# Block-product projections: ScalarE's order of copies, and who rounds the next head's queries and keys

### Which function is being tuned?

```python
def odd_layer(x, norm_g, w_in, b_forget, w_out):
    bsz, l, _ = x.shape
    hn = rmsnorm(x, norm_g)
    proj = hn @ w_in
    cuts = [C_WIDTH, 2 * C_WIDTH, 3 * C_WIDTH, 4 * C_WIDTH]
    q, k, v, z, f_logit = jnp.split(proj, cuts, axis=-1)
    log_f = jax.nn.log_sigmoid((f_logit + b_forget).astype(jnp.float32))
    shp = (bsz, l, C_HEADS, C_HEAD_DIM)
    o = forgetting_attention(q.reshape(shp), k.reshape(shp), v.reshape(shp), log_f)
    o = o * jax.nn.silu(z)
    return x + o @ w_out
```

### What does the change do?

In a unit, ScalarE copies `x5` out ahead of the rounding of block 4, not behind it. The rounding of the next head's queries and keys (two copies of 128x512 in a unit) goes from VectorE to ScalarE, between `c21` of pair 0 and the rounding of block 2 of pair 1; VectorE keeps the two subtractions. At the entry the first head's queries and keys are rounded by ScalarE as well, and their rests are taken earlier; the wait for the mask (`at_const`), the rests of operands "2" and "3" and the store of the decays are placed elsewhere. At the exit the roundings of the mix tiles, of the output projection's weights, `c21` and the gate's activation are in another order, and VectorE's rests of the mix tiles are spread.

```diff
--- before.py
+++ after.py
@@ -1849,12 +1849,13 @@
         decay_loaded = sem("decay_loaded")
         at_const = sem("at_const")
         at_first = sem("at_first")
+        at_round = sem("at_round")
         mixed_stored = sem("mixed_stored")
         mix_loaded = [sem(f"mix_loaded{j}") for j in range(len(MIX_PARTS))]
         bias_loaded = [sem("bias_loaded0"), sem("bias_loaded1")]
         od_pe = Steps(sem("od_pe"), "s vt tp pv")
-        od_act = Steps(sem("od_act"), "vn e0 e1 e2 e3 pt gs")
-        od_dve = Steps(sem("od_dve"), "dc0 dc1 dc2 dc3 diag mx0 mx1 mx2 mx3 vl rec sc0 sc1 sc2 sc3 pl mix qh qc kh kc")
+        od_act = Steps(sem("od_act"), "vn e0 e1 e2 e3 pt qh kh gs")
+        od_dve = Steps(sem("od_dve"), "dc0 dc1 dc2 dc3 diag mx0 mx1 mx2 mx3 vl rec sc0 sc1 sc2 sc3 pl mix qc kc")
 
 
         def half_k(view, token_half):
@@ -1922,9 +1923,8 @@
             steps.mark(subtract(four(s_lo[name], q), four(s_raw[name], q), four(s_hi[name], q).bitcast(F32),
                                 ALU.subtract), f"l{name}{q}")
 
-        def fold_gpsimd(pool, name):
-            for q in range(2):
-                fold_rest(pool, fold_pool, nc.gpsimd.tensor_tensor, name, q)
+        def fold_gpsimd(pool, name, q):
+            fold_rest(pool, fold_pool, nc.gpsimd.tensor_tensor, name, q)
 
         def fold_vector(dve, name, q):
             fold_rest(dve, fold_dve, nc.vector.tensor_tensor, name, q)
@@ -1943,9 +1943,9 @@
         W7_SOURCE = ("11", "11", "11", "22", "12", "21", "11")
         W7_POOL = (0, 3, 4, 5, 6)
         OUT3_RAW = [w7_raw[r] for r in (0, 2, 1, 3)]
-        OUT3_ORDER = (2, 0, 3, 1)
+        OUT3_ORDER = (0, 2, 3, 1)
         out3_loaded = [sem(f"out3_loaded{i}") for i in range(4)]
-        out3_hi = [sem(f"out3_hi{i}") for i in range(4)]
+        out3_hi = sem("out3_hi")
         x1, x5, x2 = (w7_x[:, j, :] for j in range(3))
 
         def w7_buffer(pp, role):
@@ -2020,12 +2020,12 @@
 
             act.wait_ge(out3_loaded[i], 16)
             act.wait_ge(w7_pe, 7 * W7_PAIRS - (1, 0, 3, 2)[i])
-            nc.scalar.activation(w_hi[:, i, :, :], OUT3_RAW[i], ACT.Copy).then_inc(out3_hi[i], 1)
+            nc.scalar.activation(w_hi[:, i, :, :], OUT3_RAW[i], ACT.Copy).then_inc(out3_hi, 1)
 
         def out3_gpsimd(pool):
 
-            for i in OUT3_ORDER:
-                pool.wait_ge(out3_hi[i], 1)
+            for place, i in enumerate(OUT3_ORDER):
+                pool.wait_ge(out3_hi, place + 1)
                 for k0 in (0, HK // 2):
                     part = slice(k0, k0 + HK // 2)
                     last = nc.gpsimd.tensor_tensor(w_lo[:, i, part, :], OUT3_RAW[i][:, part, :],
@@ -2038,9 +2038,9 @@
                 nc.scalar.activation(act_hi[:, ft, :], slots(arena, 26 + ft if ft < 4 else 14 + ft),
                                      ACT.Copy).then_inc(mix_hi, 1)
 
-        def out3_rest(dve):
-
-            for ft in range(HK):
+        def out3_rest(dve, tiles):
+
+            for ft in tiles:
                 dve.wait_ge(mix_hi, KT * 2 + ft + 1)
                 nc.vector.tensor_tensor(act_lo[:, ft, :], slots(arena, 26 + ft if ft < 4 else 14 + ft),
                                         act_hi[:, ft, :].bitcast(F32), ALU.subtract).then_inc(mix_early, 1)
@@ -2176,7 +2176,9 @@
                                                            w_hi[:, slot, part, :].bitcast(F32), ALU.subtract)
                         last.then_inc(w7_lo, 1)
                         if first_pair(u, pp) and i == 0:
-                            fold_gpsimd(pool, "4")
+                            fold_gpsimd(pool, "2", 1)
+                            fold_gpsimd(pool, "4", 0)
+                            fold_gpsimd(pool, "4", 1)
 
             in_twos(pool, unit)
 
@@ -2215,7 +2217,7 @@
                         gemm_two(pe, N_OUT3, 2, k0=k0, k1=k1)
 
                 if isinstance(u, int) and u == 0:
-                    pe.wait_ge(at_first, 4)
+                    pe.wait_ge(at_first, 2)
                 else:
                     V.wait(pe, "kc", u - 1)
                 for b in range(TB):
@@ -2293,8 +2295,8 @@
                 cast(0, 3)
                 out(0, "x1")
                 values(u)
+                out(0, "x5")
                 cast(0, 4)
-                out(0, "x5")
                 cast(0, 5)
                 exps(u)
                 load_decay(u + 1)
@@ -2304,6 +2306,11 @@
                 turned(u)
                 cast(1, 1)
                 out(0, "c21")
+                w7_out.wait(act, "c11", at_pair(u, 0))
+                w7_part.wait(act, "c21", at_pair(u, 0))
+                S.wait(act, "s", u)
+                A.mark(nc.scalar.activation(at_q, at_q_in, ACT.Copy), "qh")
+                A.mark(nc.scalar.activation(at_k, at_k_in, ACT.Copy), "kh")
                 cast(1, 2)
                 cast(1, 3)
                 V.wait(act, "mix", u)
@@ -2316,22 +2323,24 @@
                 cast(1, 6)
                 cast_next(0)
                 if last:
+                    act.wait_ge(w7_pe, at_pair(u, 1) * 7 + 5)
+                    for part in (0, 1):
+                        act.wait_ge(mix_loaded[part], 16)
+                        out3_round(act, range(*MIX_PARTS[part]))
+                    out3_cast(act, 0)
                     out3_cast(act, 2)
+                    act.wait_ge(mix_loaded[2], 16)
+                    out3_round(act, range(4, 5))
+                    out(1, "c21")
+                    out3_round(act, range(5, HK))
                 w7_out.wait(act, "c22", at_pair(u, 1))
                 A.mark(nc.scalar.activation(at_gate, at_gate, ACT.Silu), "gs")
                 cast_next(1)
                 if last:
-                    act.wait_ge(w7_pe, at_pair(u, 1) * 7 + 5)
-                    for (f0, f1), loaded in zip(MIX_PARTS, mix_loaded):
-                        if f1 <= HK:
-                            act.wait_ge(loaded, 16)
-                            out3_round(act, range(f0, f1))
-                        if f1 == 4:
-                            out3_cast(act, 0)
-                            out3_cast(act, 3)
-                out(1, "c21")
-                if last:
+                    out3_cast(act, 3)
                     out3_cast(act, 1)
+                else:
+                    out(1, "c21")
                 A.finish()
 
             def last_unit(u):
@@ -2349,11 +2358,13 @@
 
             evacuated(act, N_ODD + 2, lambda: nc.scalar.activation(at_v_in, ps[:, N_ODD % 2, :], ACT.Copy))
             w7_cast(act, 0, 0, 0, 0)
-            act.wait_ge(decay_stored, 16)
-            load_decay(0)
+            fg.wait(act, "cum", 0)
+            act.dma_start(decays, at_cum[0:ODD_HEADS, :]).then_inc(decay_stored, 16)
             for name in "43":
                 for q in range(2):
                     fold_round(act, name, q)
+            act.wait_ge(decay_stored, 16)
+            load_decay(0)
             w7_cast(act, 0, 0, 0, 1)
             evacuated(act, N_ODD + 3, lambda: nc.scalar.activation(at_gate, ps[:, 1 - N_ODD % 2, :], ACT.Silu))
             unit(0, 0)
@@ -2370,10 +2381,6 @@
 
             def prepare(u, par, pp, name):
                 w7_vector(dve, u, par, pp, name)
-
-            def split(src, hi, lo, done):
-                done(nc.vector.tensor_copy(hi, src), 0)
-                done(tt(lo, src, hi.bitcast(F32), ALU.subtract), 1)
 
             def decayed(u):
                 S.wait(dve, "s", u)
@@ -2421,6 +2428,9 @@
                 decayed(u)
                 prepare(u, par, 0, "T3")
                 prepare(u, par, 0, "l2")
+                if isinstance(u, int) and u == 0:
+                    fold_vector(dve, "3", 0)
+                    fold_vector(dve, "3", 1)
                 largest(u)
                 prepare(u, par, 0, "T4")
                 scaled(u)
@@ -2436,15 +2446,10 @@
                 gated(u, at_gate)
                 prepare(u, par, 1, "T4")
 
-                def done(names):
-                    def mark(ins, j):
-                        V.mark(ins, names[j])
-                        V.wait(dve, names[j], u)
-                    return mark
-
-                w7_part.wait(dve, "c21", at_pair(u, 0))
-                split(at_q_in, at_q, at_q_lo, done(("qh", "qc")))
-                split(at_k_in, at_k, at_k_lo, done(("kh", "kc")))
+                A.wait(dve, "qh", u)
+                V.mark(tt(at_q_lo, at_q_in, at_q.bitcast(F32), ALU.subtract), "qc")
+                A.wait(dve, "kh", u)
+                V.mark(tt(at_k_lo, at_k_in, at_k.bitcast(F32), ALU.subtract), "kc")
                 w7_sum_out(dve, u, 1, "c12")
                 w7_sum_out(dve, u, 1, "c22")
                 if not last:
@@ -2454,18 +2459,9 @@
                     prepare(u + 1, 1 - par, 0, "l1")
                 V.finish()
 
-            dve.wait_ge(evac_act, N_ODD + 1 - ODD_SHIFT)
-            nc.vector.tensor_copy(at_q, at_q_in).then_inc(at_first, 1)
-            dve.wait_ge(at_first, 1)
```

(24 more changed lines are left out.)

### What did one profiled run look like?

How to read it: one execution, slowest core, us unless ns; L and a number is a source line. 1 busy time by engine, 2 the same in 40 slices (tenths; PEclk the granted TensorE clock), 3 DMA queues, 4 the chain that set the end, 5 groups by cost and what they waited for, 6 DMA issues and landing times.

```text
span 2977.4 us, 52806 instructions
## 1 busy us (share of the span) xinstructions
PE 2895.6 (97%) x20478; PEld 2434.5 (82%) x20478; DVE 1646.9 (55%) x2093; ACT 1303.8 (44%) x1777; POOL 1445.8 (49%) x1037
## 2 busy tenths in 40 slices
PE   8999999999999999999999999998999999999898
PEld 6777777777777887777787777887999999999787
DVE  7556565334434118777823353129787877878412
ACT  6433444255655323333334563235455554555422
POOL 1223232433335445766743334446666666666643
PEclk9999999999999999999999999999999999999999
DMA  5111111222223432232242233432222332322433
GB/s 217 59 59 59 57 53 58 90 81 78 70 70 96 157 129 100 89 103 99 94 143 86 92 107 113 149 125 81 104 96 95 102 104 97 108 95 99 149 130 114
DMA packets 98561, 298.17 MB, mean 100 GB/s; under 512 B 10608, under 2 KB 16880, under 8 KB 97408
## 3 DMA queue, kind: packets, MB, share of 16 engines
q1 hardware_dynamic: 71440, 246.12, 24.2%
q10 hardware_dynamic: 26992, 50.22, 5.3%
HBM read 273.45 MB, written 22.84 MB: 100 GB/s over the span
## 4 chain that ended last, share of the span: by engine, by line
PE 57%; POOL 15%; issue 14%; DVE 10%; ACT 1%; DMA 1%; DVEq 0%; POOLq 0%; ACTq 0%; SPq 0%
POOL w_lo L2174 13%; PE ps L338 8%; PE ps L340 8%; PE ps L339 8%; PE ps L1032 4%; PE ps L1034 4%; PE ps L1033 4%; PE ps L1352 3%; PE ps L1354 2%; PE ps L1353 2%; DVE arena L3200 1%; POOL w_lo L3386 1%; PE ps L1417 1%; PE ps L1084 1%; DVE arena L3230 1%
## 5 line engine op out<-in xcount | busy, mean ns | idle before, releaser
L3386 POOL TENSOR_TENSOR w_lo<-raw,w_hi 128x512 fp32r<-128x512 f32 x624 | 842.3, 1372 | 1220.1 <-ACT w_hi L765 1219.0
L338 PE MATMUL ps<-act_hi,w_hi 128*128 128x512 f32 x1232 | 486.2, 395 | 10.3 <-POOL w_lo L3386 4.3
L765 ACT ACTIVATE w_hi<-raw 128x1024 fp32r<-128x1024 f32 x316 | 333.2, 1055 | 352.9 <-PE ps L340 137.2
L340 PE MATMUL ps<-act_lo,w_hi 128*128 128x512 f32 x1232 | 481.2, 391 | 0.0
L339 PE MATMUL ps<-act_hi,w_lo 128*128 128x512 f32 x1232 | 480.8, 390 | 0.0
L2174 POOL TENSOR_TENSOR w_lo<-raw,w_hi 128x512 fp32r<-128x512 f32 x150 | 234.1, 1585 | 138.6 <-ACT w_hi L2097 138.6
L1032 PE MATMUL ps<-act_hi,w_hi 128*128 128x512 f32 x736 | 294.3, 400 | 0.0
L338 PEld LDWEIGHTS ps<-act_hi,w_hi 128*128 128x128 f32 x1232 | 232.0, 188 | 71.5 <-issue 15.2
L1033 PE MATMUL ps<-act_hi,w_lo 128*128 128x512 f32 x736 | 286.9, 390 | 0.0
L1034 PE MATMUL ps<-act_lo,w_hi 128*128 128x512 f32 x736 | 286.7, 390 | 0.0
L2174 POOL TENSOR_TENSOR w_lo<-arena,w_hi 128x512 fp32r<-128x512 f32 x150 | 231.3, 1562 | 110.7 <-ACT w_hi L2097 110.4
(11 more groups left out here) (498 smaller groups left out, 5987.4 us busy)
## 6 DMA issues: line engine op xcount, KB each, us to landing
raw<-stream SPq DMA_DIRECT2D x378, 512.0 KB, 3.3
arena<-stream SPq DMA_DIRECT2D x64, 512.0 KB, 4.0
residual<-mix ACTq DMA_DIRECT2D x32, 256.0 KB, 2.0
arena<-residual ACTq DMA_DIRECT2D x32, 256.0 KB, 2.7
arena<-x_rows SPq DMA_DIRECT2D x4, 1024.0 KB, 18.3
arena<-x ACTq DMA_DIRECT2D x16, 256.0 KB, 2.7
kept_qk<-mix ACTq DMA_DIRECT2D x16, 256.0 KB, 2.1
arena<-kept_qk ACTq DMA_DIRECT2D x16, 256.0 KB, 3.7
```

Of the source, the lines that this page charges most:

```text
L338: pe.matmul(dst, w_hi[:, slot, j, :], act_hi[:, a, :], start=first, stop=False)
L340: mm = pe.matmul(dst, w_hi[:, slot, j, :], act_lo[:, a, :], start=False, stop=last)
L765: nc.scalar.activation(w_hi[:, s, :, :], src[:, s % 2, :, :], ACT.Copy).then_inc(cast_done, 1)
L3386: last = nc.gpsimd.tensor_tensor(w_lo[:, s, part, :], raw[:, s % 2, part, :], w_hi[:, s, part, :].bitcast(F32), ALU.subtract)
```

### What were the times without the change?

| what | before |
| --- | --- |
| median of three runs | 2982.36 us |
| profiled execution, its own time | 2979.24 us |
| its span in the profile | 2977.4 us |
| PE busy | 2895.6 us (97%) |
| DVE busy | 1646.9 us (55%) |
| ACT busy | 1303.8 us (44%) |
| POOL busy | 1445.8 us (49%) |
| granted TensorE clock | 0.993 of full speed |
| the units' gate activations (L2321), 15 of them | 2104.7 us to 2769.2 us |

### Faster or slower?

The kernel needs nearly the same time, 0.16% more.

The kernel after takes 2985.85 us (median of 21 runs, 2984.05 to 2988.03), beside 2980.76 us for the kernel before on the same chip (2979.27 to 2983.47). The ratio is 1.0016, with a 95% interval of 1.0010 to 1.0022: slower, by about 5 us, and not faster.

What follows compares the result with a forecast made beforehand. The prediction took TensorE to bound the stage and summed 2982.4 + 6 (loop) - 8 (entry) - 3 (exit) = 2977 us, 8 times in 10 between 2963 and 2991 us.

Steps and rivals of the forecast that it cites:

- The move alone gives about nothing: Loop: VectorE loses two roundings of about 1.5 us, off the path to block 2's rest; they fit ScalarE's idle time.
- The swap pushes the exponentials back, and some of its 1.06 us shows; I count a net cost of 0.4 us in each unit: Loop: block 4's rounding, now behind `x5`, delays the exponentials by 1.06 us; net 0.4 us in each of 14 units, +6.
- may take most of the 0.85 us away: Loop: GpSimd starts block 4's rest later, leaving VectorE alone during block 2's rest, which may remove most of that 0.85 us wait.
- Entry: -8 us forecast: Entry: the 5.0 us wait for the first keys' rest goes, and most of the 4.7 us for block 2's rest: -8.
- Exit: -3 us forecast: Exit: `c21` goes ahead of some roundings; of the 6.0 us wait for it, -3 is counted.
- this bound: Exit: the third of the output weights' rests still has to come before the next product, so only -3 of 6.0 us.
- the 11 us forecast: Entry and exit: the forecast gains of -8 us and -3 us.
- The range: Whole kernel: 8 times in 10 between 2963 and 2991 us.
- the full price of the swap: Strongest way to slower: whole 1.06 us shows in 15 units (+16), entry and exit return only 6, ending at 2992 us.

### Why was the prediction wrong?

The names used here: in each unit TensorE makes block products numbered 0 to 6, twice, and in the first round, ahead of product 5, it turns (transposes) the softmax's probabilities. VectorE has to scale these first, in four instructions of 128, 256, 384 and 512 columns, as soon as ScalarE's exponentials are there. `x5` is ScalarE's copy of product 1 out of PSUM. Each block is rounded by ScalarE, and GpSimd or VectorE then makes its rest, the value less the rounded part. `T1` and `T2` are combinations of blocks that VectorE makes ahead. The swap is the copy `x5` ahead of the rounding of block 4; the move is that of the next head's two roundings from VectorE to ScalarE.

**The main cause.** The change makes VectorE's four scalings of the probabilities end later against TensorE's products, and TensorE waits for them in each of the 15 units, 16.6 us in all (two waits, 2.2 us, before). The loop of units takes 688.7 us instead of 678.7: +13.6 us of waits for the scalings, -5.2 of waits at the start of product 2, +1.7 of TensorE's busy time. Counted from the end of product 1, the scalings end at these times (one unit of each kernel, us):

| kernel | scalings start | they take | they end | loop | ratio to before |
| --- | --- | --- | --- | --- | --- |
| before | 5.04 | 4.59 | 9.63 | 678.7 | 1 |
| after | 5.98 | 4.42 | 10.40 | 688.7 | 1.0016 |
| before, swap alone | 5.98 | 4.43 | 10.41 | 688.8 | 1.0038 |
| before, the loop's roundings on ScalarE alone | 5.04 | 5.45 | 10.49 | 686.0 | 1.0032 |
| after, swap undone | 5.03 | 5.45 | 10.48 | 685.9 | 1.0007 |
| before, exponentials ahead of block 5's rounding | 4.96 | 5.40 | 10.36 | 684.9 | 1.0018 |
| after, exponentials ahead of block 5's rounding | 5.04 | 2.36 | 7.40 | 674.1 | 0.9971 |
| the same, with a second rounding of block 4 ahead | 6.13 | 2.36 | 8.49 | 683.4 | 1.0003 |

Every kernel in which they end more than 10 us behind product 1 has a loop of 684.9 us or more. One unit stands for the others: in units 2 to 13 they end 9.4 to 9.6 us behind product 1 before, 10.4 after, 10.3 to 10.5 with the move alone, and 7.4 with the exponentials early in the kernel after. In the last row TensorE waits for block 2's rest instead, 14.9 us in the loop. Each of two parts of the change delays the end of the scalings by itself. The swap starts them 0.94 us later. The move of the roundings leaves their start alone and makes them 0.86 us longer.

**"The move alone gives about nothing": this step failed.** The prediction held that the two roundings lie on no path that TensorE waits for, since VectorE is idle behind them. With the loop's two roundings moved to ScalarE and nothing else, the kernel took 1.0032 of before, and the loop 7.3 us more. The path that the prediction looked at, which ends in block 2's rest, even gained: GpSimd's five rests ahead of the next unit took 14.6 us and not 14.9. TensorE's waits at the start of product 2 fell from 11.4 to 6.3 us in the loop, and no further, since there `x5` has to be out as well. What was missed is where GpSimd's work falls against VectorE's. With GpSimd's list 0.38 us further ahead, the first scaling (128 columns) meets one of GpSimd's instructions and takes 1.34 us, not 0.46. The gain on one path was given back, with more, on the other. The kernel before shows the same by itself: in the two units of its loop in which GpSimd's list stood 4.17 and 4.35 us ahead of `x5`, and not 3.83, the scalings took 5.48 and 5.31 us, and only there TensorE waited for them, 1.12 us each. The Trainium skill, "SBUF — State Buffer", section "SBUF: two separate sides", says that VectorE and GpSimd have a pair of ports in common; a GpSimd instruction, or a VectorE one in a two-port mode or with two SBUF inputs, takes it for its whole length while the other is blocked. The traces agree: beside GpSimd's work the scalings take 1.34, 1.40, 1.45 and 1.49 us for 128, 256, 384 and 512 columns, nearly the same for four times the data, and with GpSimd paused two of them took 0.55 us together. No trace names the mode of a scaling.

**"The swap pushes the exponentials back, and some of its 1.06 us shows; I count a net cost of 0.4 us in each unit": right in mechanism, too small in size.** The prediction charged only part of the 1.06 us by which the exponentials come later. The swap alone costs 10.1 us of the loop, 0.72 in each of 14 units. It starts the scalings 0.94 us later and ends them 0.78 later. They had no slack, as they ended just when TensorE came, so nearly all of the 0.78 us showed.

**GpSimd's rest of block 4 comes later with the swap, which "may take most of the 0.85 us away" that TensorE waits for block 2's rest in each unit: failed.** With the swap alone these waits are 11.1 us in the loop, against 11.0.

**The two costs do not add.** 10.1 and 7.3 us alone make 10.0 together, since the later start finds GpSimd at another point and the first scaling is short again (4.42 us for the four). A sum of effects, as the prediction made it, could not give this. That the price of the swap alone is the loop's whole loss is therefore an accident of where the two engines meet.

**That the exponentials' lateness is the cause is only half true.** With them as late as after (scalings start 6.13 us behind product 1's end) but GpSimd paused when the scalings begin, these took 2.36 us and TensorE did not wait for them. With the exponentials earlier than before but GpSimd at work, the kernel took 1.0018 of before. What counts is when the scalings end, and beside GpSimd they take twice as long.

**Entry: -8 us forecast, -3.4 measured.** The forecast was the whole wait of 5.0 us for the first keys' rest and most of the 4.7 us for block 2's rest. The first did go, and with it something more: the twelve score products (queries times keys) that stood right behind the wait ran at a granted clock of 0.50 before (1.2 GHz) and at 1.00 after (2.4 GHz), where no wait precedes them. Timeline of PE, before:

```profile
2057.10 3.89 PE L2223 MATMUL ps<-arena_r 128*128 128x128 f32 x12 [5.05 <-DVE arena_r L2464]
```

and after:

```profile
2053.09 2.07 PE L2225 MATMUL ps<-arena_r 128*128 128x128 f32 x12
```

But the wait for block 2's rest grew from 4.7 to 6.9 us, as TensorE came to it earlier while VectorE's list still held it up: `T1` took 3.39 us, as before, and `T2` 3.25 instead of 1.22 beside GpSimd's work. The rests of the layer input's operand "3", taken out ahead of block 2's rest, took 4.51 us where they now stand, ahead of the row maxima, and ScalarE waited 3.55 us for these maxima ahead of its exponentials. TensorE's waits in the entry fell by 1.7 us only (9.7 to 8.0, of which 0.8 are now for the scalings), and its busy time by another 1.7 (55.9 to 54.2). Behind the wait for block 2's rest both kernels have a stretch at the low clock.

**Exit: -3 us forecast, -0.8 measured.** ScalarE's copy of the last product, `c21`, is early, and TensorE's wait of 6.0 us for it is gone. But the next product also needs the third rest of the output weights, whose rounding now stands behind the gate's activation, and TensorE waits 6.5 us there instead of 1.5. The prediction had named this bound and put its price too low.

The two ends were also run without a difference in the loop. The kernel after with the swap undone and the kernel before with the loop's move alone differ at entry and exit only, and their loops take 685.9 and 686.0 us. By their traces entry and exit gave 4.0 and 1.8 us there, and the timed medians are 7.1 us apart (2983.08 and 2990.19), against the 11 us forecast. Neither end was run by itself, so which of the moved pieces at the entry cost what is read from the trace.

**The range** held the time, since it rested on the possibility that the full price of the swap shows. The sign was wrong because the loop's loss was put at 6 us instead of 10 and the gain of entry and exit at 11 instead of about 4. It also held by luck: the price of the move, which the prediction did not have, vanished beside that of the swap.

How the loop would do with no meeting of the two engines at all was not tried. The cause of the first scaling's luck in each order is read from the traces, the two odd units of the kernel before among them; no run shifted GpSimd by a fraction of an instruction alone.

### What carries over to other kernels?

When work is taken off VectorE or put in another place, look at which of its short instructions now run beside GpSimd's, and at the path on which they lie; a move that leaves them in number and in start can still make them longer, here by 0.86 us on 4.59. Where a path and its rival end within a microsecond of each other, read the slack of both before counting the gain of either: here a wait of 0.85 us a unit at one product had another, hidden one right behind it. In an engine's list a piece of work that GpSimd must follow up (here the rounding of block 5) can be put behind the work that VectorE is about to take over: with that one exchange the kernel after went from 1.0016 to 0.9971 of the time before. It helps only where GpSimd's pause then falls on VectorE's work: the same exchange in the kernel before made it slower, 1.0018, as the pause ended 0.09 us ahead of the first scaling.

### What did the runs show of the hardware?

- Four VectorE scalings, 1280 columns in all, took 2.36, 4.42, 4.59 or 5.45 us with the same four instructions, by what GpSimd did in those microseconds. Single ones beside GpSimd took 1.34 to 1.49 us for 128 to 512 columns.
- The same holds the other way, in the unit before the change that is read above: GpSimd's rest of one block (two halves) took 3.63 us at 2423.11, beside VectorE's operations on 512 and 1024 columns, and 2.56 us at 2435.48, where VectorE had one of 0.42 us and then sat idle.
- The granted TensorE clock was 0.50 behind a wait of 5.05 us at the entry, where twelve score products took 3.89 us, and 1.00 without the wait, where they took 2.07.
